# A mixture-of-experts decoder step on one core: all gate/up steps split into three one-pass products, rows on 128 partitions

**Profiler page.** How to read it: one execution, slowest core, us unless ns; L and a number is a source line. 1 busy time by engine, 2 the same in 40 slices (tenths; PEclk the granted TensorE clock), 3 DMA queues, 4 the chain that set the end, 5 groups by cost and what they waited for, 6 DMA issues and landing times.

```text
span 1106.2 us, 18400 instructions
## 1 busy us (share of the span) xinstructions
PE 1059.6 (96%) x5865; PEld 784.0 (71%) x5865; DVE 803.6 (73%) x1581; ACT 632.1 (57%) x932; POOL 246.3 (22%) x204
## 2 busy tenths in 40 slices
PE   6999999999999899999999999999999999999991
PEld 5999458998589685566666666666666666666670
DVE  4733834537544444799998989899899988989893
ACT  4384343433743613666676667666766666666763
POOL 1001220211000102314323223322323233233331
PEclk6999999999999999999999999999999999999996
DMA  9601336070970916899999999999999999999945
GB/s 296 232 1 43 142 132 229 3 308 26 419 254 15 398 61 183 251 333 358 366 367 365 367 373 366 366 362 364 372 370 361 361 365 369 351 366 368 347 128 172
DMA packets 63558, 301.70 MB, mean 273 GB/s; under 512 B 13176, under 2 KB 15844, under 8 KB 36887
## 3 DMA queue, kind: packets, MB, share of 16 engines
q1 hardware_dynamic: 47038, 261.93, 61.7%
q0 software_dynamic: 16480, 39.24, 15.0%
HBM read 282.65 MB, written 36.17 MB: 288 GB/s over the span
## 4 chain that ended last, share of the span: by engine, by line
PE 89%; DMA 5%; DVE 2%; ACT 2%; issue 1%; SPq 1%; DVEq 0%; POOLq 0%; ACTq 0%
PE pair L180 18%; PE pair L2007 15%; PE pair L2032 15%; PE pair L1998 10%; PE pair L2014 8%; PE pair L1756 5%; PE pair L1985 5%; PE pair L1660 3%; DMA regB<-in_exp_w_down 2%; PE pair L1958 1%; PE pair L1838 1%; PE pair L2021 1%; PE pS L1970 1%; DMA regA<-in_w_in 1%; PE pair L1846 1%
## 5 line engine op out<-in xcount | busy, mean ns | idle before, releaser
L794 POOL DMA_INDIRECT acc_rows<-regL x64 | 120.5, 1883 | 416.6 <-DMA acc_rows<-regL 259.3
L2032 PE MATMUL pair<-hi_parts,act_parts 128*96 128x512 f32 x512 | 163.2, 400 | 1.2 <-DVE act_parts L1598 1.2
L2007 PE MATMUL pair<-hi_parts,x_parts 128*96 128x512 f32 x512 | 132.4, 401 | 0.0
L2032 PEld LDWEIGHTS pair<-hi_parts,act_parts 128*96 128x96 f32 x512 | 79.6, 165 | 28.2 <-DVE act_parts L1598 1.3
L2007 PEld LDWEIGHTS pair<-hi_parts,x_parts 128*96 128x96 f32 x512 | 79.8, 165 | 27.8 <-issue 1.9
L778 POOL DMA_INDIRECT regL<-h_rows,regL x67 | 76.5, 1142 | 61.6 <-DVE regL L1444 31.2
L180 PE MATMUL pair<-h_hi,w_parts 128*128 128x260 f32 x384 | 82.4, 283 | 0.4 <-DVE y_lo L1196 0.4
L1594 DVE TENSOR_TENSOR regB_lo<-regB,hi_parts 128x2048 fp32r<-128x2048 f32 x32 | 73.1, 2284 | 10.8 <-ACT hi_parts L1110 10.8
L1594 DVE TENSOR_TENSOR regA_lo<-regA,hi_parts 128x2048 fp32r<-128x2048 f32 x32 | 73.1, 2284 | 7.7 <-ACT hi_parts L1110 7.6
L1604 DVE TENSOR_SCALAR regL<-pair,regL 96x512 f32<-96x512 f32 x64 | 47.7, 746 | 40.9 <-PE pair L2032 40.8
L1092 ACT ACTIVATE regL<-pair 96x256 f32<-96x256 f32 x64 | 24.3, 379 | 92.4 <-PE pair L2014 92.4
(11 more groups left out here) (363 smaller groups left out, 2411.3 us busy)
## 6 DMA issues: line engine op xcount, KB each, us to landing
regA<-in_exp_w_gate SPq DMA_DIRECT2D x32, 1024.0 KB, 10.5
regA<-in_exp_w_up SPq DMA_DIRECT2D x32, 1024.0 KB, 18.3
regA<-in_exp_w_down SPq DMA_DIRECT2D x32, 1024.0 KB, 19.8
regB<-in_exp_w_down SPq DMA_DIRECT2D x32, 1024.0 KB, 19.3
regB<-in_exp_w_gate SPq DMA_DIRECT2D x16, 1024.0 KB
regB<-in_exp_w_up SPq DMA_DIRECT2D x16, 1024.0 KB
regC<-in_exp_w_gate SPq DMA_DIRECT2D x16, 1024.0 KB, 10.3
regC<-in_exp_w_up SPq DMA_DIRECT2D x16, 1024.0 KB, 20.5
```

Of the source, the lines that this page charges most:

```text
L794: pool.indirect_dma_start(acc_rows, bass.IndirectOffsetOnAxis(ap=sidx[0:SLOTS, r:r + 1].bitcast(U32), axis=0), yX[r][0:SLOTS, :], None, bo ...
L2007: pe.matmul(gu_out, x_parts[:, x, k, :], hi, start=False, stop=False, skip_group_check=True)
L2032: ins = pe.matmul(pair[2][0:SLOTS, h, :], act_parts[:, x, k, :], w[:, k, h * 512:(h + 1) * 512], start=k == 0 and s == 0, stop=k == KF - 1 ...
```

**Old kernel.**

| what | value |
|---|---|
| time, median of 3 runs (lowest to highest) | 1105.15 us (1104.37 to 1106.2) |
| the profiled execution: own time, span | 1107.92 us, 1106.2 us |
| TensorE busy, share of the span | 1059.6 us, 96% |
| VectorE busy | 803.6 us, 73% |
| ScalarE busy | 632.1 us, 57% |
| GpSimd busy | 246.3 us, 22% |
| chain that ended last, by engine | PE 89%, DMA 5%, DVE 2%, ACT 2% |

**Reference program.**

```python
def route(h, w_r, bias):
    scores = jax.nn.sigmoid(h.astype(jnp.float32) @ w_r.astype(jnp.float32))   # (520, 64)
    ...                                     # top 8 of 64 experts for each token, in 4 of 8 groups
    return eidx, w

def body(acc, blk):                         # one block: rows of one expert
    tok, wt, e = blk
    xb = h_pad[tok]                         # rows x 1024
    a = jax.nn.silu(xb @ w_gate[e]) * (xb @ w_up[e])      # 1024 x 256 each
    yb = (a @ w_down[e]).astype(jnp.float32) * wt[:, None]  # 256 x 1024
    return acc.at[tok].add(yb), None
```

**Change tried.** All eight gate/up steps are split, so a block has 24 one-pass matmuls and no whole ones. They come in the order high-high (8), low-high (8), high-low (8). ScalarE's second cast and VectorE's second subtraction of the rows and of the weights grow with the two more steps, except that the low part of the eighth step of the weights is made by GpSimd, in its own order ahead of the next gather. A block still holds 96 rows, but they lie on 128 partitions, three used of every four, and the transposes, the slot counts and the products have 128 columns of rows; the unused ones are zeroed once. ScalarE scales both halves of the down result, VectorE none. The router's two halves of the tokens go to two column ranges (64 each) of TensorE and into one PSUM bank.

```diff
-CUT_K = 6
+LAST_K = KD - 1
 SPLIT_RING = 3
 SLOTS = 96
+BANKS, LIVE, WIDE = P // 4, 3, 4
...
+        def live(v):
+
+            return v.rearrange("p k (g q) -> p k g q", q=WIDE)[:, :, :, 0:LIVE]
+
+        def live_of(v):
+            return v.rearrange("p (k g q) -> p k g q", g=BANKS, q=WIDE)[:, :, :, 0:LIVE]
...
+            pool.memset(x_parts[:, :, :, :].bitcast(F32), 0.0).then_inc(gath_zero, 1)
+            pool.memset(act_parts[:, :, :, :].bitcast(F32), 0.0).then_inc(gath_zero, 1)
+            pool.memset(oneh, 0.0).then_inc(gath_zero, 1)
...
-                pool.indirect_dma_start(gath[g][0:SLOTS, :], None, h_rows,
-                                        bass.IndirectOffsetOnAxis(ap=idx[0:SLOTS, r:r + 1].bitcast(U32), axis=0),
+                pool.indirect_dma_start(gath[g], None, h_rows,
+                                        bass.IndirectOffsetOnAxis(ap=idx[:, r:r + 1].bitcast(U32), axis=0),
                                         bounds_check=limit, oob_is_err=False).then_inc(gath_in[g], 16)
+
+            def leave_last(r, b):
+                pool.wait_ge(gu_hi, b * 2 + 2)
+                pool.tensor_tensor(GU_LO[r][:, :, LAST_K * FE:KD * FE], WG[r][:, :, LAST_K * FE:KD * FE],
+                                   hi_more[r % PAIR][:, :, LAST_K - HALF_K, :].bitcast(F32), ALU.subtract).then_inc(gu_lo_last, 1)
 
             def scatter(r, b, first=False):
                 pool.wait_ge(sidx_ready, b + 2)
                 pool.wait_ge(down_a, b + 2)
-                pool.wait_ge(down_d, b + 2)
...
-                pool.indirect_dma_start(acc_rows, bass.IndirectOffsetOnAxis(ap=sidx[0:SLOTS, r:r + 1].bitcast(U32), axis=0),
-                                        yX[r][0:SLOTS, :], None, bounds_check=limit, oob_is_err=False,
+                pool.indirect_dma_start(acc_rows, bass.IndirectOffsetOnAxis(ap=sidx[:, r:r + 1].bitcast(U32), axis=0),
+                                        yX[r], None, bounds_check=limit, oob_is_err=False,
...
             def step_of_block(i, j):
 
                 b = i * RING + j
+                leave_last(j, b)
                 gather((j + 3) % PAIR, (j + 3) % RING, b + 3)
                 scatter((j - 1) % RING, b - 1)
...
             def turn(b):
                 a.wait_ge(turned, b + (1 + RING))
-                a.copy(x_parts[:, 0, 0:HALF_K, :].rearrange("p k n -> p (k n)"), pair[1][:, 0, 0:HALF_K * SLOTS]).then_inc(x_hi, 1)
-                a.copy(hX.rearrange("p k n -> p (k n)"), pair[1][:, 1, (CUT_K - HALF_K) * SLOTS:HALF_K * SLOTS])
-                a.copy(x_parts[:, 0, HALF_K:CUT_K, :].rearrange("p k n -> p (k n)"),
-                       pair[1][:, 1, 0:(CUT_K - HALF_K) * SLOTS]).then_inc(turned_a, 1)
+                a.copy(live(x_parts[:, 0, 0:HALF_K, :]), live_of(pair[1][:, 0, 0:HALF_K * P])).then_inc(x_hi, 1)
+                a.copy(live(x_parts[:, 0, HALF_K:KD, :]), live_of(pair[1][:, 1, 0:HALF_K * P])).then_inc(turned_a, 1)
 
             def at(b):
                 a.wait_ge(at_made, b + 1)
                 a.wait_ge(down_made, b + RING)
-                a.copy(act_parts[:, 0].rearrange("p k n -> p (k n)"), pair[0][:, 1, 0:KF * SLOTS]).then_inc(at_hi, 1)
+                a.copy(live(act_parts[:, 0]), live_of(pair[0][:, 1, 0:KF * P])).then_inc(at_hi, 1)
 
             def cut_down(r, b, q):
 
@@ -1114,12 +1138,12 @@
                 a.wait_ge(wg_in[r], q * 32 + 32)
                 a.wait_ge(gu_made, b + (1 + RING - PAIR))
                 a.copy(gu_his[r % PAIR].rearrange("p s k f -> p s (k f)"), WG[r][:, :, 0:HALF_K * FE]).then_inc(gu_hi, 1)
-                a.copy(hi_more[:, r % PAIR].rearrange("p s k f -> p s (k f)"), WG[r][:, :, HALF_K * FE:CUT_K * FE]).then_inc(gu_hi, 1)
+                a.copy(hi_more[r % PAIR][:, :, :, :].rearrange("p s k f -> p s (k f)"), WG[r][:, :, HALF_K * FE:KD * FE]).then_inc(gu_hi, 1)
 
             def down(r, b):
                 a.wait_ge(down_made, b + (1 + RING))
                 a.wait_ge(sidx_ready, b + 2)
-                a.activation(yX[r][0:SLOTS, 0:512], pair[2][0:SLOTS, 0, :], ACT.Copy, scale=swl[0:SLOTS, r:r + 1]).then_inc(down_a, 1)
+                a.activation(halves(yX[r]), pair[2][:, :, :], ACT.Copy, scale=swl[:, r:r + 1]).then_inc(down_a, 1)
...
-                v.tensor_tensor(oneh, iots.unsqueeze(1).to_broadcast((P, NTT, SLOTS)),
-                                slot[:, :, bass.ds(e, 1)].to_broadcast((P, NTT, SLOTS)), ALU.is_equal)
+                v.tensor_tensor(live(oneh), iots.rearrange("p (g q) -> p g q", q=LIVE).unsqueeze(1).to_broadcast((P, NTT, BANKS, LIVE)),
+                                slot[:, :, bass.ds(e, 1)].unsqueeze(3).to_broadcast((P, NTT, BANKS, LIVE)), ALU.is_equal)
...
-                    v.tensor_tensor(GU_LO[r][:, :, HALF_K * FE:CUT_K * FE], WG[r][:, :, HALF_K * FE:CUT_K * FE],
-                                    hi_more[:, r % PAIR].bitcast(F32).rearrange("p s k f -> p s (k f)"), ALU.subtract).then_inc(gu_lo, 1)
+                    v.tensor_tensor(GU_LO[r][:, :, HALF_K * FE:LAST_K * FE], WG[r][:, :, HALF_K * FE:LAST_K * FE],
+                                    hi_more[r % PAIR][:, :, 0:LAST_K - HALF_K, :].bitcast(F32).rearrange("p s k f -> p s (k f)"), ALU.subtract).then_inc(gu_lo, 1)
...
-                for first, last, n in ((0, HALF_K, 1), (HALF_K, CUT_K, 2)):
+                for first, last, n in ((0, HALF_K, 1), (HALF_K, KD, 2)):
                     v.wait_ge(x_hi if n == 1 else turned_a, b + 1)
-                    ins = v.tensor_tensor(x_parts[:, 1, first:last, :].rearrange("p k n -> p (k n)"),
-                                          pair[1][:, n - 1, 0:(last - first) * SLOTS],
-                                          x_parts[:, 0, first:last, :].bitcast(F32).rearrange("p k n -> p (k n)"), ALU.subtract)
+                    ins = v.tensor_tensor(live(x_parts[:, 1, first:last, :]), live_of(pair[1][:, n - 1, 0:(last - first) * P]),
+                                          live(x_parts[:, 0, first:last, :].bitcast(F32)), ALU.subtract)
                 ins.then_inc(turned_d, 1)
...
-            def down(r, b):
-                v.wait_ge(down_made, b + (1 + RING))
-                v.wait_ge(sidx_ready, b + 2)
-                v.tensor_scalar(yX[r][0:SLOTS, 512:D], pair[2][0:SLOTS, 1, :], swl[0:SLOTS, r:r + 1], None, ALU.mult).then_inc(down_d, 1)
...
-                down((j - 1) % RING, b - 1)
...
             def router(ks):
-                p = J.begin(pe, "rt") if ks[0] == 0 else J.place[J.no["rt"]]
+                q = J.begin(pe, "rt") if ks[0] == 0 else J.place[J.no["rt"]]
                 pe.wait_ge(rw_in, 32)
                 for k in ks:
                     pe.wait_ge(h3_made, k + 1)
                     for h in range(2):
-                        ins = pe.matmul(pair[p][0:NE, h, 0:HALF], rw[:, k, :], h3[:, k, h * HALF:(h + 1) * HALF],
+                        ins = pe.matmul(bank[q][h * NE:(h + 1) * NE, 0:SIDE_N], rw[:, k, :], h3[:, k, h * SIDE:h * SIDE + SIDE_N],
                                         start=k == 0, stop=k == KD - 1, skip_group_check=True)
...
-                    logits = logT.rearrange("p h n -> p (h n)")
                     for u, (u0, w) in enumerate(TILES):
-                        ins = pe.transpose(pair[p][0:w, 0, u * NE:(u + 1) * NE], logits[0:NE, u0:u0 + w], ident[0:NE, 0:NE])
+                        h = int(u0 >= SIDE)
+                        side = slice(h * NE, (h + 1) * NE)
+                        ins = pe.transpose(pair[p][0:w, h, u * NE:(u + 1) * NE], logT[side, u0 - h * SIDE:u0 - h * SIDE + w], ident[side, side])
                     J.made_by(ins)
...
-                    ins = pe.transpose(pair[1][:, k // 4, (k % 4) * SLOTS:(k % 4 + 1) * SLOTS], g3[0:SLOTS, k, :], ident[0:SLOTS, 0:SLOTS])
+                    ins = pe.transpose(pair[1][:, k // 4, (k % 4) * P:(k % 4 + 1) * P], g3[:, k, :], ident[:, :])
                 ins.then_inc(turned, 1)
 
-            gu_out = pair[0][0:SLOTS, 0, :].rearrange("p (s f) -> p s f", s=2)
-
-            def gate_up_whole(r, b, q, first=False):
-
-                pe.wait_ge(wg_in[r], q * 32 + 32)
+            gu_out = pair[0][:, 0, :].rearrange("p (s f) -> p s f", s=2)
+
+            def gate_up(r, b, first=False):
+
+                w = GU_LO[r].rearrange("p s (k f) -> p s k f", k=KD)
+                hi = [gu_his[r % PAIR][:, :, k, :] if k < HALF_K else hi_more[r % PAIR][:, :, k - HALF_K, :] for k in range(KD)]
                 pe.wait_ge(turned_a, b + 1)
                 if not first:
                     pe.wait_ge(act_b, b)
-                w = WG[r].rearrange("p s (k f) -> p s k f", k=KD)
-                for k in range(CUT_K, KD):
-                    pe.matmul(gu_out, hX[:, k - CUT_K, :], w[:, :, k, :], start=k == CUT_K, stop=False, skip_group_check=True)
-
-            def gate_up_parts(r, b):
-
-                pe.wait_ge(gu_hi, b * 2 + 2)
+                for k in range(KD):
+                    if k % HALF_K == 0:
```

(107 more changed lines are left out.)

4 lines of the change are left out of this document (2 added, 2 removed).

**Forecast.** TensorE, waiting for ScalarE's second cast, was to bound the block loop: at 10.15 us a step the 61 steady steps lose about 10 us, the router gives back perhaps 2, hence 1113 us, range 1090 to 1138 (8 in 10).

**After the run.** The kernel now needs 8.6% more time.

| what | before | after |
|---|---|---|
| time, median | 1105.22 us | 1201.63 us (1201.09 to 1201.94, 4 runs) |
| ratio, 95% interval | | 1.0863 (1.0841 to 1.0885) |
| the profiled execution's span | 1106.2 us | 1199.9 us |
| one step of the block loop, steady | 9.98 us | 11.50 us |

The kernel became 96 us slower. The block loop starts 4 us earlier than before (the second block's transposes begin at 446.0 us in place of 450.0), so the loss lies in the 64 blocks: 1.52 us for each steady step.

What follows compares the result with a forecast made beforehand.

Steps and rivals of the forecast that it cites:

- The step that failed: Block loop: TensorE's last gate/up matmul may wait for GpSimd's subtraction, queued behind a scatter taking 1.93 us to issue; no time given.
- The step that was right but too small: Block loop: TensorE waits 0.4 to 0.7 us a step for ScalarE's second cast, making a step 10.0 to 10.5 us.
- TensorE's own work: Block loop: gate/up falls from 5.97 to 5.55 us, transposes may grow from 0.86 to 1.15: 9.6 to 9.9 a step.
- The other limits: Block loop: the DMA engines (1.02 of their time) and VectorE (91%) soon limit a faster TensorE.
- The other side: Block loop: matmuls 0.01 us shorter, casts overlapping more, a 9.75 us step held by DMA, about 1090 us; faster: chance 0.28.
- The router: In the router's matmuls: the change gives back perhaps 2 us, half of their time at best.

**Why the prediction was wrong.**

Forecast were 1113 us, with 1090 to 1138 as the range; measured were 1201.6 us. The direction, slower, was right; the size was not, since the largest cost had no term.

**The main cause.** GpSimd works in order. Its new subtraction, which makes the low part of the eighth weight step, stood behind a scatter (the indirect DMA that adds a block's rows to the output), and TensorE's last gate/up matmul waits for the subtraction. So each step became a ring that closes through the scatter and the subtraction, 11.50 us long in place of 9.98. With only the order on GpSimd changed, so that the subtraction comes ahead of the scatter, the kernel took 1137.2 us: 64 of the 96 us lost were the place in the queue. With the subtraction given to VectorE it took 1127.1 us, 10 us less again. What held the scatter is less sure. The profile's chain of waits names ScalarE's scaled down result behind two weight casts; but the scatter ended 1.47 us after VectorE's second weight subtraction in all 53 steps from 496 us on, which names VectorE. No run parted the two.

**The step that failed.** The prediction said that the last matmul "may wait" for the subtraction behind the scatter, and then gave that wait no term: its step of 10.0 to 10.5 us ended at the second cast and the 20 matmuls after it. A named wait without a time was in effect set to zero. In the changed kernel TensorE stood 0.85 us a step before that matmul, and the path through GpSimd made the step 11.50 us. Most terms of that path, as the chain has it, were in the trace of before: transposes 0.86, rows twice 0.48, casts twice 1.93, a scatter 1.93, a matmul 0.23, and from these two rows (the first of 700 to 1000 us, the second of an earlier stage) the down result twice 0.70 and a subtraction's cost on GpSimd from an addition of 520 columns, 1.3:

```profile
L1122 ACT ACTIVATE regL<-pair,regL 96x512 f32<-96x512 f32 x30 | 20.9, 698 | 0.0
L727 POOL TENSOR_TENSOR regL<-regL 128x520 f32<-128x520 f32 x7 | 9.3, 1326 | 66.0 <-ACT regL L845 66.0
```

In a row they make 10.5 us, above the 10.15 that was assumed but still 1 us short of the step. What the sum lacks is above all the 1.02 us from ScalarE's end to the start of the scatter, and a scatter that took 2.2 us.

**The step that was right but too small.** The prediction said that TensorE would wait 0.4 to 0.7 us a step for ScalarE's longer second cast, now that no whole matmuls cover it, with 10.15 us a step. With the subtraction given to VectorE the step was 10.36 us, inside the 10.0 to 10.5 forecast, and the weight loads stood idle 0.8 us for the cast: the kernel took 1127.1 us, inside the range. With four more matmuls also put ahead of that wait it took 1106.4 us, so the wait was worth 21 us.

**TensorE's own work.** Foreseen were 9.6 to 9.9 us a step. With VectorE making all low parts and four more matmuls ahead of the second cast TensorE's step was 9.97 us, of which some 0.23 us were a wait for VectorE's low part: 9.7 us of work, so this held. The eight transposes took 0.90 us, nearly the 0.86 of before, in place of up to 1.15.

**The other limits.** Foreseen was that VectorE or the DMA engines would stop a faster TensorE soon. In the changed kernel they did not come to it (DMA 0.92 busy). Once GpSimd's subtraction and the wait for the second cast were both gone, the step was 9.97 us with DMA at 1.01 and VectorE at 98%, and TensorE waited up to 0.5 us a step for VectorE's second subtraction. That agrees, and with it the change as a whole gained nothing over before (1106.4 against 1106.2 us); which of the two limits comes next was not tried.

**The other side.** As the way to a faster kernel the prediction named matmuls 0.01 us shorter with 128 columns of rows. They did not show: twelve down matmuls took 2.78 us in the run with both waits gone and 2.76 before.

**The router.** Foreseen were 2 us from the router's product, split over two column ranges of TensorE. Its matmuls start between 358.5 and 369.6 us in the trace before and between 357.9 and 365.4 us after, and the block loop starts 4 us earlier. It was not run alone.

**What to carry to other kernels.**

An engine that works in order gives a new instruction every wait that stands ahead of it in the queue. Before moving work to an idle engine, follow its queue back from the new instruction, through what each wait there stands behind on the other engines, and add it up until the path closes: the ring's length, not the engine's busy share (GpSimd's was 22% before the change), is the price. Where another engine's instruction always ends a fixed time ahead of a queued one, as VectorE's subtraction did here (1.47 us ahead of the scatter's end), it belongs to the ring too, even if the chain of waits does not name it. A wait that one can name belongs into the sum with a time, even a rough one.

**What the runs showed of the hardware.**

The timeline of the changed kernel, 860 to 884 us, where VectorE's copy meets GpSimd's subtraction (start us, length us, engine, line):

```profile
866.16 2.33 DVE L1458 COPY regL<-regL 128x15 bf16 x1
866.59 1.85 POOL L801 TENSOR_TENSOR regA_lo<-regA,hi_more 128x512 fp32r<-128x512 f32 x1
```

The copy was held: it ended at 868.49 us, GpSimd's subtraction at 868.44, and the two ends lay 0.03 to 0.05 us apart in every steady step. The same copy took 0.17 us where no GpSimd instruction stood beside it, and an addition in its place was held as long (2.33 us). The copy's record begins 0.43 us ahead of the subtraction's, while the scatter still ran; what held it at first is not shown. With GpSimd's subtraction moved ahead of the scatter, the two engines subtracted side by side. Where GpSimd's began first, VectorE's 128x1536 took 2.86 us in place of 1.75 and ended 1.62 us after GpSimd's. Where VectorE's began first it took its 1.75 us, and GpSimd's 128x512 took 1.88 us in place of 1.27.

The Trainium skill, "SBUF — State Buffer", section "Who interferes with whom", has it that a VectorE instruction with two SBUF inputs, or a copy in a two-port mode, and a GpSimd instruction that reads SBUF take turns on a shared port, one fully blocked by the other. By that rule, the trace agrees: the copy, or the addition with two SBUF inputs in its place, ended 0.05 us after the subtraction, and of two subtractions the one that began second took longer.

A scatter's record hides a hold as well. With 128 rows it took 1.58 to 1.69 us in 49 of 61 cases once the subtraction stood ahead of it, and 2.2 us in the changed kernel, where it always ended 1.47 us after VectorE's second weight subtraction. With the subtraction ahead, seven that began during VectorE's first weight subtraction took 3.06 to 3.51 us, and they too ended 1.47 us after it.

There is also time before a scatter begins: in the changed kernel 1.02 to 1.15 us lay between the end of ScalarE's result and the scatter's start in each of those 53 steps, shown as "issue" and sequencer steps in the chain.
